# Two more 1 MB weight buffers, a gate row without a broadcast load, and fused logits in a two-block transformer kernel

## What was changed

`RAW` goes from 4 to 5, and a slot OVER_PE opens over qpe and kpe once all 20 transposes are done. The gate's bias row is loaded as one row (4 KB) and added by GpSimd to row 0 of the sum that the matmul with ones spreads over the partitions, instead of being loaded to all 128; the matmuls stand a little earlier, in banks 4 and 6, and the wait for the gate row stands behind the first out1 product. The second load of x is split in own tile and rest. The logits' negated scale is folded into the gain of q, bias and mask are negated, and one tensor_tensor_reduce adds and takes the minimum, in place of an add and a reduce; the exponential has scale -1. The scratch sq_d moves from qm to qpe, so ScalarE's wait ahead of the latent products' evacuation goes.

```diff
 GRP = 1024
-RAW = 4
+RAW = 5
 SPLIT = 2
...
     c_act = at("c_act", [P, 8])
+    q_gain = at("q_gain", [P, 3])
+    gate_b = at("gate_b", [1, D], F32, w_hi_at)
+    pe_at = top[0]
     qpe, kpe = at("qpe", [P, TT, 256]), at("kpe", [P, TT, 256])
...
     sq_k = at("sq_k", [P, 1024], F32, dq_at - TT * 512 * 8)
-    sq_d = at("sq_d", [P, TT, 256], F32, qm_at)
+    sq_d = at("sq_d", [P, TT, 256], F32, pe_at)
     r = Region(pro)
...
     r1 = Region(qt_at)
-    gate_b, gate_row, otmp = r1("gate_b", [P, D]), r1("gate_row", [P, D]), r1("otmp", [P, 2, CH])
+    r1.o += 4 * D
+    gate_row, otmp = r1("gate_row", [P, D]), r1("otmp", [P, 2, CH])
     diag = r1("diag", [P, TT, P])
...
     W_HI = slots("w_hi", w_hi_at, piece_at["up1"] + 3, piece_at["down0"])
+    OVER_PE = slots("pe", pe_at, N_PIECES)
     OVER_V = slots("v", post + 8192 * 2, piece_at["down0"] + 1, piece_at["down0"] + 2)
...
     SUM, TR = (0, 1), (2, 3)
+    GATE_BANK = (4, 6)
...
                      + [knT[:, f, :] for f in range(4)] + [kpT[:, f, :] for f in range(2)])
-    transposed_gain = ([col("dq")] * 4 + [col("dk")] * 4 + [col("mqn")] * 4 + [col("mqp")] * 2 + [col("mkn")] * 4
+    transposed_gain = ([q_gain[:, 0:1]] * 4 + [col("dk")] * 4 + [q_gain[:, 1:2]] * 4 + [q_gain[:, 2:3]] * 2 + [col("mkn")] * 4
                        + [col("mkp")] * 2)
...
                 sp.wait_ge(s("branch_out"), 1)
+            elif slot in OVER_PE:
+
+                sp.wait_ge(s("trd"), 20)
             elif slot in OVER_D:
...
-                    pool.wait_ge(s("d_logit"), 8)
+                    pool.wait_ge(s("d_max"), 8)
                 pool.tensor_tensor(w_lo[h % SPLIT][:, :, 0:w],
...
         for t in range(TT):
-            ins = pool.tensor_scalar(mask[:, t, :], keys[:, :], lim_c[:, t:t + 1], NEG, ALU.is_ge, ALU.mult)
+            ins = pool.tensor_scalar(mask[:, t, :], keys[:, :], lim_c[:, t:t + 1], -NEG, ALU.is_ge, ALU.mult)
         ins.then_inc(s("pool_set"), 1)
...
             pool.wait_ge(ada_done, a + 1)
-        pool.engine_nop().then_inc(s("pool_set"), 1)
+        pool.wait_ge(s("gate_b_loaded"), 16)
+        pool.tensor_tensor(gate_sum[0:1, :], gate_sum[0:1, :], gate_b[:, :], ALU.add).then_inc(s("pool_set"), 1)
         lo_upto(B[-1]["end"] + 2)
...
             if i >= 2:
-                pe.wait_ge(s("d_logit"), 2 * (i - 1))
+                pe.wait_ge(s("d_max"), 2 * (i - 1))
             for c in range(2):
...
             if i >= 1:
-                pe.wait_ge(s("m_logit"), i)
+                pe.wait_ge(s("m_max"), i)
             pe.matmul(bank[4][:, :], qnT[:, h, tk], knT[:, h, :], start=True, stop=False)
...
-        pe.wait_ge(s("d_logit"), 32)
-        pe.wait_ge(s("m_logit"), 16)
+        pe.wait_ge(s("d_max"), 32)
+        pe.wait_ge(s("m_max"), 16)
         pe.wait_ge(s("mixed_ready"), 3)
...
+                pe.wait_ge(s("pool_set"), 4)
+                pe.wait_ge(s("m1_lo"), MIXED_ORDER.index(6) + 1)
+                for i in range(2):
+                    last = pe.matmul(bank[GATE_BANK[i]][:, :], ones[:, :], gate_sum[:, CH * i:CH * i + CH], start=True, stop=True)
+                last.then_inc(s("gate_mm"), 1)
                 pe.wait_ge(s("mixed_ready"), 5)
...
                 out1_own(a, k, n == 0, False)
-        pe.wait_ge(s("pool_set"), 4)
-        for i in range(2):
-            last = pe.matmul(bank[i][:, :], ones[:, :], gate_sum[:, CH * i:CH * i + CH], start=True, stop=True)
-        last.then_inc(s("gate_mm"), 1)
         pe.wait_ge(s("m1_hi"), KT)
...
+        gemm(E[0], M1h, M1l, before_bank=before_out1)
         pe.wait_ge(s("gate_row"), 1)
-        gemm(E[0], M1h, M1l, before_bank=before_out1)
         gemm(E[1], M1h, M1l, bank_done=s("out1_rows"), before_bank=lambda i, j: beside_out1(6 + 3 * i + j))
...
                 act.wait_ge(s(f"bias_stored{m % 2}"), 16 * BIAS_RING // 2)
-            act.activation(bias_out[:, m % BIAS_RING, :], bias_bank(m)[:, :], ACT.Copy).then_inc(s("bias_evacuated"), 1)
+            act.activation(bias_out[:, m % BIAS_RING, :], bias_bank(m)[:, :], ACT.Copy, scale=-1.0).then_inc(s("bias_evacuated"), 1)
             act.wait_ge(s("bias_evacuated"), m + 1)
...
             elif c["name"] == "k":
-                act.wait_ge(s("normed"), 2)
                 products_out(0, 1)
...
                 act.wait_ge(lo_ready, c["end"])
+                act.dma_start(gate_b[:, :], A["gate_b"]).then_inc(s("gate_b_loaded"), 16)
                 for i in range(4):
...
                 act.wait_ge(s(kind + "_max"), n_maps * i + c + 1)
-                act.activation(P_, P_, ACT.Exp, bias=m_[:, n:n + 1], accum_out=s_[:, n:n + 1]).then_inc(s(kind + "_exp"), 1)
+                act.activation(P_, P_, ACT.Exp, bias=m_[:, n:n + 1], scale=-1.0, accum_out=s_[:, n:n + 1]).then_inc(s(kind + "_exp"), 1)
...
         act.wait_ge(s("mixed_ready"), 5)
-        act.dma_start(X[:, :, :], A["x"].rearrange("(t p) d -> p t d", p=P)).then_inc(s("x_again"), 16)
-        act.dma_start(gate_b[:, :], A["gate_b"].broadcast_to([P, D])).then_inc(s("x_again"), 16)
+        act.dma_start(X[:, TT - 1, :], A["x"][(TT - 1) * P:TT * P, :]).then_inc(s("x_own_again"), 16)
+        act.dma_start(X[:, 0:TT - 1, :], A["x"][0:(TT - 1) * P, :].rearrange("(t p) d -> p t d", p=P)).then_inc(s("x_again"), 16)
         mixed_hi(KT - 1, KT)
...
                     dve.wait_ge(half_done, h - SPLIT + 1)
+                if h == B[-1]["end"]:
+
+                    dve.wait_ge(s("pool_set"), 4)
                 dve.tensor_copy(w_hi[h % SPLIT][:, :, 0:w],
...
         line.mark(dve.tensor_scalar(sub_cols[:, :], col("sub"), 1.0 - LAM_INIT, None, ALU.mult))
+        for i, (gain, width) in enumerate((("dq", DQK), ("mqn", MQK), ("mqp", MQK))):
+            line.mark(dve.tensor_scalar(q_gain[:, i:i + 1], col(gain), -width ** -0.5, None, ALU.mult))
         line.settle()
...
                 n = 2 * (i % 2) + c
-                dve.scalar_tensor_tensor(LP[:, i % 2, c, :], bank[n][:, :], DQK ** -0.5, bias_of(i),
-                                         ALU.mult, ALU.add).then_inc(s("d_logit"), 1)
-            for c in range(2):
-                n = 2 * (i % 2) + c
-                dve.wait_ge(s("d_logit"), 2 * i + c + 1)
-                dve.tensor_reduce(nmax[:, n:n + 1], LP[:, i % 2, c, :], AX, ALU.max, negate=True).then_inc(s("d_max"), 1)
+                dve.tensor_tensor_reduce(LP[:, i % 2, c, :], bank[n][:, :], bias_of(i), 1.0, -NEG, ALU.add, ALU.min,
+                                         nmax[:, n:n + 1]).then_inc(s("d_max"), 1)
...
                 dve.wait_ge(s("m_tr"), i - 1)
-            dve.scalar_tensor_tensor(LM[:, i % 2, :], bank[4][:, :], MQK ** -0.5, mask[:, i % 4, :],
-                                     ALU.mult, ALU.add).then_inc(s("m_logit"), 1)
-            dve.wait_ge(s("m_logit"), i + 1)
-            dve.tensor_reduce(nmax2[:, i % 2:i % 2 + 1], LM[:, i % 2, :], AX, ALU.max, negate=True).then_inc(s("m_max"), 1)
+            dve.tensor_tensor_reduce(LM[:, i % 2, :], bank[4][:, :], mask[:, i % 4, :], 1.0, -NEG, ALU.add, ALU.min,
+                                     nmax2[:, i % 2:i % 2 + 1]).then_inc(s("m_max"), 1)
...
         dve.wait_ge(s("gate_mm"), 1)
-        dve.wait_ge(s("x_again"), 32)
         for i in range(2):
-            line.mark(dve.tensor_tensor(gate_row[:, CH * i:CH * i + CH], bank[i][:, :], gate_b[:, CH * i:CH * i + CH],
-                                        ALU.add))
+            line.mark(dve.tensor_copy(gate_row[:, CH * i:CH * i + CH], bank[GATE_BANK[i]][:, :]))
         line.settle()
...
         dve.wait_ge(s("own_out"), 1)
+        dve.wait_ge(s("x_own_again"), 16)
         line.mark(residual_add(TT - 1, 0, 3))
...
         dve.wait_ge(half_done, E[0]["end"])
+        dve.wait_ge(s("x_again"), 16)
         for t in range(TT - 1):
```

## The program it belongs to

```python
mod = silu(c) @ ada_w + ada_b; shift, scale, gate = split(mod, 3)
h = rms_norm(x, norm_g) * (1 + scale) + shift
dq, dk, dv, cq, ckv, kr, g = split(h @ w_in)
dq, dk = rms_norm(dq), rms_norm(dk)                # 4 heads x 2 maps of 64
q_m = rms_norm(rope(rms_norm(cq) @ w_uq))          # 4 heads of 192
k_m = rms_norm([rms_norm(ckv) @ w_uk, rope(kr)]); v_m = rms_norm(ckv) @ w_uv
p_d = softmax(where(allowed, dq @ dk.T * 64**-0.5 + bias, -1e30))
o_d = rms_norm((p_d[0] - lam * p_d[1]) @ dv) * (1 - lam_init)
o_m = softmax(where(allowed, q_m @ k_m.T * 192**-0.5, -1e30)) @ v_m
x = x + gate * ((concat(o_d, o_m) * silu(g)) @ w_out)
# second block
h = rmsnorm(x); proj = h @ w_in_2                  # 13320 columns
merged = sigmoid(g_ml) * (y_ml @ w_ml_proj) + sigmoid(g_sc) * (y_sc @ w_sc_proj) + sigmoid(g_sb) * (y_sb @ w_sb_proj)
x = x + merged @ w_out
x = x + square(relu(rmsnorm(x) @ w_up)) @ w_down
return rmsnorm(x)
```

## Where the time went without the edit

| what | value |
|---|---|
| time, median of 3 runs (range) | 809.0 us (806.92 to 845.14) |
| the profiled execution: time, span of the slowest core | 807.92 us, 806.1 us |
| TensorE, VectorE, GpSimd, ScalarE busy | 711.6, 403.4, 244.9, 212.1 us |
| DMA moved | 150.83 MB, mean 187 GB/s |
| line 2119 VectorE LP<-psum,bias, one; line 2124 VectorE nmax<-LP, one (both of 270 to 320 us) | 679 ns, 675 ns |
| 670 to 729 us: TensorE busy, DMA share | 54.70 of 59.00 us, 0.96 |

### Profiler output for the unedited kernel

How to read it: one execution, slowest core, us unless ns; L and a number is a source line. 1 busy time by engine, 2 the same in 40 slices (tenths; PEclk the granted TensorE clock), 3 DMA queues, 4 the chain that set the end, 5 groups by cost and what they waited for, 6 DMA issues and landing times.

```text
span 806.1 us, 9380 instructions; the slowest of 8 cores (800.0 to 806.1 us)
## 1 busy us (share of the span) xinstructions
PE 711.6 (88%) x3820; PEld 430.2 (53%) x3820; DVE 403.4 (50%) x648; ACT 212.1 (26%) x404; POOL 244.9 (30%) x104
## 2 busy tenths in 40 slices
PE   1675979979999899899599899999999999999964
PEld 0243647757788465456375655555547746553321
DVE  5789867727698899996223413211402007721000
ACT  0542131120212666455010313211010016611000
POOL 4635654617275993500022322222202000000000
PEclk9877999989999999999799999999999999999999
DMA  7997233211313244104913475948798788999994
GB/s 175 323 298 204 79 105 86 71 53 52 101 57 104 79 127 122 41 0 140 296 61 105 133 252 180 299 161 283 243 303 285 257 298 276 339 334 325 333 333 172
DMA packets 53714, 150.83 MB, mean 187 GB/s; under 512 B 4608, under 2 KB 6304, under 8 KB 53672
## 3 DMA queue, kind: packets, MB, share of 16 engines
q1 hardware_dynamic: 46168, 137.00, 53.7%
q10 hardware_dynamic: 7504, 13.23, 5.5%
HBM read 145.50 MB, written 4.46 MB: 186 GB/s over the span
## 4 chain that ended last, share of the span: by engine, by line
PE 63%; DVE 12%; issue 12%; DMA 7%; SPq 3%; ACT 2%; POOL 1%; ACTq 0%; POOLq 0%; DVEq 0%
PE psum L772 29%; PE psum L1079 9%; PE psum L979 3%; DMA slot_w_hi<-in_ada_w 3%; DMA gate_b<-in_gate_b 2%; PE psum L837 2%; PE psum L1282 2%; SPq L629 2%; DMA raw<-in_w_in 2%; PE psum L971 2%; PE psum L955 1%; PE psum L946 1%; PE psum L1262 1%; PE psum L954 1%; PE psum L1309 1%
## 5 line engine op out<-in xcount | busy, mean ns | idle before, releaser
L662 POOL TENSOR_TENSOR w_lo<-raw,w_hi 128x2048 fp32r<-128x2048 f32 (+1 forms) x24 | 111.2, 4633 | 220.8 <-DVE w_hi L1865 220.8
L673 POOL TENSOR_TENSOR rstd<-stat,neg_half 128x1 f32<-128x1 f32 (+5 forms) x17 | 30.6, 1803 | 296.6 <-DVE stat L2033 130.8
L772 PE MATMUL psum<-w_hi,h_hi 128*128 128x512 f32 (+1 forms) x256 | 103.8, 406 | 0.0
L772 PE MATMUL psum<-w_hi,h_lo 128*128 128x512 f32 (+1 forms) x256 | 100.5, 392 | 0.0
L772 PE MATMUL psum<-w_lo,h_hi 128*128 128x512 f32 (+1 forms) x256 | 100.4, 392 | 0.0
L1865 DVE CAST w_hi<-raw 128x2048 fp32r<-128x2048 f32 (+1 forms) x24 | 29.0, 1210 | 76.0 <-PE psum L772 61.7
L1079 PE MATMUL psum<-raw,h_own 128*64 128x512 f32 x256 | 60.9, 603 | 1.4 <-DMA raw<-in_w_in 1.4
L1934 DVE TENSOR_SCALAR steps<-keys,thr 128x512 bf16<-128x512 f32 x105 | 58.2, 623 | 4.1 <-PE psum L837 4.1
L772 PEld LDWEIGHTS psum<-w_hi,h_hi 128*128 128x128 f32 x256 | 48.3, 189 | 19.8 <-issue 9.2
L687 POOL TENSOR_SCALAR steps<-keys,thr 128x512 bf16<-128x512 f32 x23 | 47.7, 2083 | 31.9 <-PE psum L837 24.6
L772 PEld LDWEIGHTS psum<-w_hi,h_lo 128*128 128x128 f32 x256 | 48.4, 189 | 10.8 <-issue 1.0
(11 more groups left out here) (453 smaller groups left out, 1288.8 us busy)
## 6 DMA issues: line engine op xcount, KB each, us to landing
raw<-in_w_in SPq DMA_DIRECT2D x50, 1024.0 KB, 7.2
raw<-in_ada_w SPq DMA_DIRECT2D x8, 1024.0 KB, 6.9
raw<-in_w_out SPq DMA_DIRECT2D x5, 1024.0 KB, 7.0
bias_scratch<-bias_out ACTq DMA_DIRECT2D x16, 256.0 KB, 3.5
raw<-in_w_kT SPq DMA_DIRECT2D x4, 1024.0 KB, 8.3
raw<-in_w_sc_proj SPq DMA_DIRECT2D x4, 1024.0 KB, 6.3
slot_v<-in_w_down SPq DMA_DIRECT2D x4, 1024.0 KB, 20.0
bias<-bias_scratch ACTq DMA_DIRECT2D x12, 256.0 KB, 3.3
```

Source lines behind the costliest of these rows:

```text
L662: pool.tensor_tensor(w_lo[h % SPLIT][:, :, 0:w], slot_buf[fill_slot[fill_of["half", h]]][:, 0:HK * w].rearrange("p (k n) -> p k n", k=HK), ...
L673: pool.tensor_tensor(rstd[:, a:a + n], stat[:, a:a + n], neg_half[:, 0:n], ALU.pow).then_inc(s("rstd_ready"), 1)
L772: last = pe.matmul(out, lhs, rhs, start=(i == 0 and k == 0 and a == 0), stop=(i == c["halves"] - 1 and k == HK - 1 and a == 2))
```

## Forecast, written ahead of the run

TensorE was taken to bound most of the kernel, waiting for weights at the end. Terms 9 + 2 + 4.6 + 5 + 6 = 27 us, less 2 for surfacing waits, gave 784 us, range 776 to 793.

## Measured

Faster: a run takes 3.4% less time than it did.

The kernel took 780.68 us as the median of 9 runs, against 808.02 us for the kernel before: ratio 0.9655, 95% interval 0.9644 to 0.9666, so 27.9 us less (0.0345 x 808.02). Four of the experiments ran on a chip where whole dies were slowed; for them the text gives the median span of the undisturbed cores, the single ones whose granted clock lay within 0.012 of the best (775.4 us over 71 such cores for the kernel after, on its own chip).

What follows compares the result with a forecast made beforehand.

Steps and rivals of the forecast that it cites:

- Gate row: Before the first out1 product: TensorE's 9.0 us wait for gate_row goes, and another 2 us from slower matmuls after it.
- The 2 us for the clock: 48 matmuls after the gate_row wait took 13.60 us against 11.20 earlier; without the pause the clock should not dip.
- Latent products: TensorE's 4.6 us wait for ScalarE's vm, held until the first norm because sq_d lay over qm, goes.
- Softmax: Three VectorE reduces dropped per step; 5 us for the stage, as TensorE idles 5.2 us only from 320 to 345.
- Buffers: Last stage, TensorE waiting for weights: two more buffers filled in earlier slack, 2 MB at 334 GB/s, give 6 us.
- The 2 us taken off for waits that surface: Deduction of 2 us from the summed gains, for waits that surface behind those removed.
- The feared stall at the new wait for GpSimd's gate sum: VectorE stalls in the softmax; part of the no-gain case with full DMA queues, 806 us; within 2% was given 0.10.

## Review

### Why the prediction was right, and where its terms were off

- The main cause of the 27.9 us is waits of TensorE that went, with the slower clock behind them, and not the buffers: TensorE's idle time fell by 22.8 us, its busy time by 4.2. Undone one at a time, with the rest of the change kept, the parts cost: the gate row's load and order 9.2 us, the fused logits 7.1, ScalarE's early evacuation of the latent products 4.8, the two buffers 3.2, and 32 bytes of address 2.5; together 26.8. The 7.1 and 4.8 set cores of one chip against cores of another. Counted inside each profile, from the 48 bias products (90 us, in both kernels) to the end, as medians of its cores at full clock (two cores for the logits and two for the latent products, eight for the others), the same five are 7.5, 6.1, 6.9, 2.8 and 2.5 us, together 25.8, where the whole change makes 27.2 (712.7 to 685.6). So a single part is known to about 2 us.
- Gate row, forecast 9 us of waiting and 2 us of slower products behind it: both right in place (8.8 and 2.3 us with the old handling put back), 7.5 to 9.2 us at the end. With the change ScalarE's loads of constants before the second block took longer, and TensorE waited 0.9 to 2.4 us for h_lo, the low part of the rows that enter the second block, where it had been 1.0 to 1.2. In the kernel before the granted clock was 1.00 while TensorE worked, up to 390 us; then it stood idle, and the clock was 0.50 from 394 to 402 us and 1.00 again from 404 us, when the products behind the pause ran, with a mean of 0.83 over them; after the change it is 1.00 all through. The 2 us for the clock was a correct reading. By the Trainium skill (TensorE: Matmul & The Clock Gate, Part 1) the clock has two levels, 1.2 and 2.4 GHz, and "activity releases the throttle"; the trace agrees, with 0.50 in the pause and 1.00 once TensorE worked again.
- Latent products, forecast 4.6 us: the wait was right, the term too small. With the wait alone put back TensorE waited 4.7 us, the stage took 7.8 us longer, and from the bias products to the end it was 6.9 us more (4.8 by spans of cores of different chips). The forecast left out the clock behind this pause, though it priced it behind the other one: the 4 matmuls there took 3.75 us before and 1.72 after, and with the wait put back the granted clock was 0.62 from 162 to 171 us.
- Softmax, forecast 5 us from TensorE's idle time between 320 and 345 us: the term was too small. With the logits made in two operations again the kernel took 7.1 us more, and TensorE waited 7.4 us instead of 1.6 for AM, the combined weights of the two maps that VectorE makes. The forecast took the idle time of one window and dropped the 2.7 us from 262 to 320 us; the two windows together, 7.85 us in the kernel before, are near the 7.9 us by which the stage grew.
- Buffers, forecast 6 us as 2 MB at 334 GB/s: mis-sized, 3 us. Taken out of the kernel after they cost 0.0039 of the time, put alone into the kernel before they gave 0.0038. The step that failed is that a free buffer is filled as soon as there is slack. SyncE issues one list in order, and the fills that reuse attention and mLSTM memory (issued at 637.40, 646.52 and 681.69 us) wait for those stages and pin all behind them. From the last one on 25 fills are left with or without the buffers, and the DMA engines are full until 765 us.
- Not forecast at all: 32 bytes of a small new tile made the first block's products 2.3% quicker (10.94 us against 11.20 for 48). Undone in the kernel after it cost 2.5 us; done alone in the kernel before it gained nothing (ratio 1.000), where the wait for the gate row was 10.1 us in the profile instead of 9.0.
- The 2 us taken off for waits that surface: the one that surfaced, for h_lo, is 0.9 us between the medians of the cores and 1.4 on the slowest. The feared stall at the new wait for GpSimd's gate sum did not come: the sum ended at 302.86 us, VectorE's cast began at 309.82.

So the 784 us that were forecast against 780.7 measured are a sum in which the mechanisms of the waits held and that of the buffers did not. Its terms were 2 to 4 us too high for the gate row and 3 us too high for the buffers, about 2 us too low for the latent products, 1 to 2 us too low for the logits, and one of 2.5 us was missing. That errors of both signs nearly cancel is luck.

### What to carry to other kernels

A stage-bound wait inside an in-order list of loads caps what more buffers can give: find the last such wait before the stretch where DMA is full, and count what can be loaded between it and the one before. Price an idle gap of TensorE with the clock behind it, from the same group of matmuls at both levels, and a fused VectorE operation by all waits for what comes after it in program order, not by the idle time of one window. Before crediting a change with a small gain, look whether the pitch of untouched matmuls has changed with the addresses.

### What the runs showed of the hardware

- A shift of 32 bytes of tiles behind q_gain switched the pitch of the first block's float32r products between 227.9 and 233.3 ns (10.94 and 11.20 us over 48), with the granted clock at 1.00 in both. It moves the stationary operands; w_hi and w_lo, the moving ones, stay put. Which bits of the address matter was not tried.
- VectorE's add with a minimum took 0.69 us and 0.08 us for reading the result, where the add and the reduce took 0.68 us each.
- ScalarE's queue took 0.47 to 1.84 us to issue the same small load. That the stream of weights on SyncE's queue is the cause was not tested.
- The step behind a cast of weights has AM at 3.4 us instead of 0.75, kernel after, VectorE in order of time:

```profile
306.85 0.75 DVE L2158 SCALAR_TENSOR_TENSOR AM<-LP,rsum 128x512 f32<-128x512 f32 x1
...
312.78 3.41 DVE L2158 SCALAR_TENSOR_TENSOR AM<-LP,rsum 128x512 f32<-128x512 f32 x1
```

  GpSimd's w_lo ran from 311.11 to 315.64 us, and AM, started at 312.78, ended half a microsecond after it. The Trainium skill (SBUF — State Buffer, Terms) has VectorE and GpSimd share a port pair that is "exclusive, held for the full instruction"; this trace agrees. In the kernel before AM took 2.36 us in the same step, since VectorE, with two more reduces between the cast and AM, came to it later: a microsecond of what the fusion saved goes into this wait, twice.
